# Two channel factors as single rows spread by TensorE, and HGRN's q in two parts around RG's first unit

**Trace summary.** The page is one execution under the profiler, slowest core; times in us unless marked ns, Lnnn a source line. Parts: engine busy times, 40 slices in busy tenths (PEclk is TensorE's granted clock), DMA queues, the critical chain, the costliest instruction groups (busy, mean ns, idle before and its releaser), DMA issues.

```text
span 254.7 us, 4523 instructions; the slowest of 8 cores (252.1 to 254.7 us)
## 1 busy us (share of the span) xinstructions
PE 246.2 (97%) x1560; PEld 165.9 (65%) x1560; DVE 115.9 (45%) x184; ACT 113.0 (44%) x176; POOL 18.0 (7%) x47
## 2 busy tenths in 40 slices
PE   5899999999999999999999999999999999999993
PEld 5688858877644456998888987854663333466662
DVE  0668468897988694299627058013150000000002
ACT  2596699964529648993321481720022221200001
POOL 3004710021221000000000010100000000000000
PEclk9999999999999999999999999999999999999999
DMA  6999999999999999999999989999999999999931
GB/s 138 306 322 313 340 331 338 366 328 301 309 336 339 350 335 321 315 315 349 336 338 341 288 273 309 349 287 318 340 328 350 325 331 324 321 331 345 333 141 41
DMA packets 22058, 78.98 MB, mean 310 GB/s; under 512 B 2578, under 2 KB 2834, under 8 KB 22036
## 3 DMA queue, kind: packets, MB, share of 16 engines
q1 hardware_dynamic: 22036, 78.69, 93.9%
HBM read 78.42 MB, written 0.26 MB: 309 GB/s over the span
## 4 chain that ended last, share of the span: by engine, by line
PE 67%; DMA 16%; SPq 14%; issue 1%; ACT 0%; DVE 0%; DVEq 0%; ACTq 0%
DMA arena<-in_wu 16%; PE pown L1174 14%; SPq L335 11%; PE pacc L1132 6%; PE pacc L1134 6%; PE pacc L1133 6%; PE pown L1147 3%; PE pacc L1174 3%; PE pacc L1194 2%; PE pown L1194 2%; SPq L339 2%; PE pacc L1289 2%; PE pacc L1332 2%; PE pacc L1333 2%; PE pacc L1334 2%; PE pown L1163 1%
## 5 line engine op out<-in xcount | busy, mean ns | idle before, releaser
L1174 PE MATMUL pown<-arena 128*64 128x512 f32 x128 | 28.8, 597 | 0.1
L1132 PE MATMUL pacc<-hhi,whi 128*128 128x512 f32 x72 | 28.8, 400 | 0.0
L1133 PE MATMUL pacc<-hlo,whi 128*128 128x512 f32 x72 | 28.1, 390 | 0.0
L1134 PE MATMUL pacc<-hhi,low 128*128 128x512 f32 x64 | 25.0, 390 | 0.0
L1083 DVE TENSOR_TENSOR arena<-pacc,gains 128x256 f32<-128x256 f32 x1 | 0.4, 425 | 53.5 <-ACT arena L708 53.5
L1194 PE MATMUL pacc<-arena 128*64 128x256 f32 x160 | 24.1, 380 | 0.2 <-DMA arena<-in_wu 0.2
L1174 PE MATMUL pown<-arena,hown 128*64 128x512 f32 x96 | 23.9, 601 | 0.0
L1194 PE MATMUL pc<-arena 128*64 128x256 f32 x128 | 19.1, 379 | 0.0
L1174 PEld LDWEIGHTS pown<-arena 128*64 128x64 f32 x128 | 8.7, 136 | 15.7 <-issue 15.7
L465 ACT ACTIVATE whi<-arena 128x1024 fp32r<-128x1024 f32 x13 | 13.5, 1052 | 10.7 <-PE pacc L1134 10.3
L758 DVE TENSOR_TENSOR low<-arena,whi 128x1024 fp32r<-128x1024 f32 x12 | 14.5, 1220 | 7.1 <-ACT whi L465 7.1
(11 more groups left out here) (294 smaller groups left out, 450.5 us busy)
## 6 DMA issues: line engine op xcount, KB each, us to landing
arena<-in_wu SPq DMA_DIRECT2D x136, 512.0 KB, 17.4
arena<-in_xw SPq DMA_DIRECT2D x7, 512.0 KB, 10.4
arena<-in_xs SPq DMA_DIRECT2D x4, 512.0 KB, 17.5
arena<-in_first_xw SPq DMA_DIRECT2D x1, 534.5 KB, 5.1
gains<-in_gains SPq DMA_DIRECT2D x1, 512.0 KB, 17.4
arena<-in_rgw SPq DMA_DIRECT2D x1, 256.0 KB, 16.1
out_y<-arena SPq DMA_DIRECT2D x2, 128.0 KB, 1.8
gains<-in_gain SPq DMA_DIRECT2D x2, 2.0 KB
```

Source lines behind the costliest of these rows:

```text
L1132: mm(bank, left[0], right[0], start=(k == 0), stop=False)
L1133: mm(bank, left[0], right[1], start=False, stop=False)
L1134: last = mm(bank, left[1], right[0], start=False, stop=(k == KT - 1))
L1174: last = mm(bank[OWN * half:OWN * half + OWN], tile, raw_tile(U)[:, 512 * half:512 * half + 512], start=(k == 0), stop=(k == n_k - 1))
```

**Old kernel.**

| what | value |
|---|---|
| median of 3 runs | 255.28 us (255.19 to 255.29) |
| the profiled execution, its own time | 256.26 us |
| its span, slowest core (all: 252.1 to 254.7) | 254.7 us |
| TensorE busy | 246.2 us, 97% of the span |
| VectorE, ScalarE busy | 115.9, 113.0 us |
| moved | 78.98 MB, mean 310 GB/s |
| queue q1's share of 16 DMA engines | 93.9% |
| chain that ended last | PE 67%, DMA 16%, SyncE's queue 14% |
| factors of norms 1 and 2 | one DMA, 512.0 KB |

**Computes.**

```python
h = rms_norm(x, ln_gains[l, 0])
proj = h @ w_in[l]        # (512, 1024) @ (1024, 7168)
(rg_x, sb_q, sb_k, sb_v, hg_q, hg_f, hg_i, hg_g,
 gate_a, gate_b, gate_c) = jnp.split(proj, split_points, axis=-1)
y_a = rg_lru(causal_depthwise_conv(rg_x, ...), ...)
y_b = stick_breaking_attention(sb_q, sb_k, sb_v)
y_c = hgrn2_branch(hg_q, hg_f, hg_i, hg_g, ...)
merged = (sigmoid(gate_a) * (y_a @ w_branch[l, 0]) + sigmoid(gate_b) * (y_b @ w_branch[l, 1])
          + sigmoid(gate_c) * (y_c @ w_branch[l, 2]))
x = x + rms_norm(merged @ w_out[l], ln_gains[l, 1])
h2 = rms_norm(x, ln_gains[l, 2])
m = jnp.square(jax.nn.relu(h2 @ w_up[l])) @ w_down[l]     # 1024 -> 4096 -> 1024
x = x + rms_norm(m, ln_gains[l, 3])
```

**Modification.** The order of the weights becomes: HGRN's q units 0 and 1, RG's unit 0, HGRN's q units 2 and 3, RG's units 1 and 2; TensorE follows it. The two factors come as rows (2 x 2 x 512) by ScalarE's queue, TensorE spreads them into PSUM, and VectorE copies them to SBUF. The idle products are 3 ahead of the spread and 3 behind. The first piece comes as two DMAs, x first, then the weights.

```diff
-PLAN = ([("full", 5, range(4)), ("own", 4, range(4)), ("full", 0, range(3)),
-         ("own", 1, range(4)), ("full", 0, range(3, 4)), ("own", 7, range(4))]
+PLAN = ([("full", 5, range(4)), ("own", 4, range(2)), ("full", 0, range(1)), ("own", 4, range(2, 4)),
+         ("full", 0, range(1, 3)), ("own", 1, range(4)), ("full", 0, range(3, 4)), ("own", 7, range(4))]
...
+HQ_UNITS = (U_HQ, U_HQ + 1, U_HQ + 3, U_HQ + 4)
...
-WARM = 8
+WARM = 3
...
-            sp.dma_start(arena[:, HEAD - N_PAR:HEAD + 1024], first_xw_in).then_inc(piece_there(0)[0], 16)
+            sp.dma_start(arena[:, HEAD - N_PAR:HEAD + 512], first_x_in).then_inc(piece_there(0)[0], 16)
+            sp.dma_start(raw_tile(0)[:, 0:512], first_w_in).then_inc(first_half, 16)
...
-            for U in (*FULL_UNITS[4:6], *range(U_HQ, FULL_UNITS[4]), *range(FULL_UNITS[6], U_G)):
+            for U in (FULL_UNITS[4], *HQ_UNITS[0:2], FULL_UNITS[5], *HQ_UNITS[2:4], *range(FULL_UNITS[6], U_G)):
                 load_unit(U)
...
-            sp.dma_start(gains[:, 0:2], gains_in).then_inc(gains_got, 16)
...
+            for half in range(2):
+                act.dma_start(gains[OWN * half:OWN * half + 1, 0:2], gains_in[half:half + 1]).then_inc(gains_got, 16)
             tables(EXP_LN_SET)
...
             act.wait_ge(const_ready, 1)
+            act.wait_ge(h_lo, 5)
...
-            copy_own(0, U_HQ)
+            copy_own(0, HQ_UNITS[-1])
...
-            dve.wait_ge(*piece_there(0))
+            dve.wait_ge(first_half, 16)
...
+                if k in (2, 3):
+                    dve.wait_ge(gains_got, 34)
+                    step(v.tensor_copy(gains[:, k - 2], pown[:, k - 2]))
...
-            dve.wait_ge(gains_got, 16)
...
-            def spread_gain3(bank):
+            def spread_gain(i, bank):
                 for half in range(2):
                     row = slice(OWN * half, OWN * half + 1)
-                    mm(bank[OWN * half:OWN * half + OWN], ones[row, 0:OWN], gains[row, 2], start=True, stop=True)
+                    last = mm(bank[OWN * half:OWN * half + OWN], ones[row, 0:OWN], gains[row, i], start=True, stop=True)
+                return last
...
             keep_busy(pside[:, 0:P], WARM)
+            pe.wait_ge(gains_got, 32)
+            for i in range(2):
+                spread_gain(i, pown[:, i]).then_inc(gains_got, 1)
+            keep_busy(pside[:, 0:P], WARM)
...
-            own_tile(0, U_HQ)
+            own_tile(0, HQ_UNITS, range(2))
             full_unit(1, 0)
+            own_tile(0, HQ_UNITS, range(2, 4))
```

More of the change, by code:

```diff
@@ L120, with trunk @@
 PLACES = landing_places()
-def trunk(nc, first_xw_in, xw_in, xs_in, wu, gains_in, gain3_in, rgw_in_, first_in, out):
+def trunk(nc, first_x_in, first_w_in, xw_in, xs_in, wu, gains_in, gain3_in, rgw_in_, first_in, out):
     with ExitStack() as ctx:
@@ L251, in trunk @@
         first_in_place = [sem(f"first_in_place{i}") for i in range(KT - 1)]
+        first_half = sem("first_half")
         xs_got = [sem(f"xs_got{i}") for i in range(4)]
@@ L544, in _, with copy_own @@
             split_hi(6)
-            def copy_own(i, U0):
-                act.wait_ge(unit_used, U0 + 4)
+            def copy_own(i, last_unit):
+                act.wait_ge(unit_used, last_unit + 1)
                 mark(a_.activation(psb[:, i], pown[:, i, 0:256], ACT.Identity, scale=rstd_twice), own_copied)
             forget_keys(0)
-            copy_own(0, U_HQ)
+            copy_own(0, HQ_UNITS[-1])
             forget_keys(1)
@@ L568, in _ @@
             level_exp(2)
-            copy_own(1, U_SQ)
+            copy_own(1, U_SQ + 3)
             act.wait_ge(const_ready, 2)
@@ L1139, in full_unit, with own_tile @@
                 last.then_inc(unit_used, 1)
-            def own_tile(bank, U0, mid=None):
-                for u in range(4):
-                    wait_unit(U0 + u)
+            def own_tile(bank, units, us=range(4), mid=None):
+                for u in us:
+                    wait_unit(units[u])
                     for kk in range(2):
@@ L1147, in own_tile @@
                             last = mm(pown[OWN * half:OWN * half + OWN, bank, 0:256], hown[:, 2 * u + kk],
-                                      raw_tile(U0 + u)[:, 512 * kk + 256 * half:512 * kk + 256 * half + 256],
+                                      raw_tile(units[u])[:, 512 * kk + 256 * half:512 * kk + 256 * half + 256],
                                       start=(u == 0 and kk == 0), stop=(u == 3 and kk == 1))
@@ L1374, in _ @@
             pe.wait_ge(h_lo, KT + 2)
-            own_tile(0, U_HQ)
+            own_tile(0, HQ_UNITS, range(2))
             full_unit(1, 0)
+            own_tile(0, HQ_UNITS, range(2, 4))
             full_unit(1, 1)
             full_unit(1, 2, lambda: turn_q(0))
-            own_tile(1, U_SQ)
+            own_tile(1, range(U_SQ, U_SQ + 4))
             level(0)
@@ L1383, in _ @@
             pe.wait_ge(own_copied, 1)
-            own_tile(0, U_G, lambda: turn_q(1))
+            own_tile(0, range(U_G, U_G + 4), mid=lambda: turn_q(1))
             level(2)
@@ L1450, in _ @@
             pe.wait_ge(gain3_got, 32)
-            spread_gain3(pacc[:, 0])
+            spread_gain(2, pacc[:, 0])
             keep_busy(pown[:, 1, 0:P], 2)
@@ L1527, in _build @@
     nc = bass.Bass("TRN2", target_bir_lowering=False, dynamic_dma_scratch_size=1024)
-    shapes = {"first_xw": (P, N_PAR + 1024), "xw": (KT - 1, P, 1024), "xs": (4, P, D),
-              "wu": (NU - BLOCKS_IN, P, 1024), "gains": (P, 2, 512), "gain3": (2, 512), "rgw": (P, 2, 4, OWN), "first": (2, S // OWN)}
+    shapes = {"first_x": (P, N_PAR + 512), "first_w": (P, 512), "xw": (KT - 1, P, 1024), "xs": (4, P, D),
+              "wu": (NU - BLOCKS_IN, P, 1024), "gains": (2, 2, 512), "gain3": (2, 512), "rgw": (P, 2, 4, OWN), "first": (2, S // OWN)}
     args = [nc.dram_tensor(f"in_{k}", s, F32, kind="ExternalInput").ap() for k, s in shapes.items()]
@@ L1557 @@
         axis=1))
-    gains = np.ascontiguousarray(np.repeat(a(ln_gains)[0, 1:3].reshape(2, 2, 1, 512), OWN, axis=2)
-                                 .reshape(2, P, 512).transpose(1, 0, 2))
+    gains = np.ascontiguousarray(a(ln_gains)[0, 1:3].reshape(2, 2, 512).transpose(1, 0, 2))
     gain3 = np.ascontiguousarray(a(ln_gains)[0, 3].reshape(2, 512))
@@ L1575 @@
         xs_tok = np.ascontiguousarray(padded.reshape(4, P, D))
-        maps.append({"in_first_xw": np.ascontiguousarray(np.concatenate((par, pieces[0, 0]), axis=1)),
+        maps.append({"in_first_x": np.ascontiguousarray(np.concatenate((par, x_t[0, 0]), axis=1)),
+                     "in_first_w": np.ascontiguousarray(w0[0, 0]),
                      "in_xw": np.ascontiguousarray(pieces.reshape(KT, P, 1024)[1:]), "in_xs": xs_tok,
```

**Effect.** Run time went up by 0.94%.

The changed kernel takes 257.83 us (median of 4 runs, 257.53 to 258.5) against 255.28 us (255.19 to 255.4): a ratio of 1.0094, 95% interval 1.0063 to 1.0124. Four sessions of measurements followed, each on another chip and each with the kernel before beside the changed ones. One of them had both kernels again and gave 258.37 against 255.73 us for the kernel before, a ratio of 1.0109 (1.0079 to 1.0138). In the other three the kernel before itself took 257.6 to 258.1 us, so times are compared by ratios within a session, never by microseconds across sessions. The ratios are formed over the runs of a session and are not the quotients of the medians printed beside them.

A forecast was written before the change was run, and what follows sets the result against it. The kernel was taken as bound twice, by TensorE and by transfers filling the DMA engines at about 330 GB/s. From 255.28 us, 0.7 for HGRN's q and 0.2 for the saved transfer, start 0, gave 254.4 us, range 253.5 to 255.4.

The forecast's parts named there:

- The start costs or gives little: Ahead of the first real products: starting near 9.5 us, twelve at the full clock end near 12.3; counted 0, 0.8 us either way.
- As before: At the start: the first twelve real products would end near 12.3 us, the same as in the kernel before.
- The 0.7 us for HGRN's q in two parts: HGRN's q tile, 4.40 us against 3.67 with weights there: splitting it around a 5.5 us full unit saves about 0.7 us.
- The saved 512 KB: Broadcast factors no longer moved: about 1.5 us of DMA time, mostly lengthening the dip at 145 to 150 us; counted 0.2 us.
- The named way to slower: At the start: rows land at 6 to 7 us, TensorE stays at half clock, 2 us are lost, time about 256.5 us.

**Why the prediction was wrong.**

Forecast were 254.4 us and a faster kernel; measured were 257.83 us against 255.28, a ratio of 1.0094 (1.0063 to 1.0124), and 1.0109 when repeated.

**The main cause of the measured time is that TensorE's real work starts later and at the half clock, because the spread runs ahead of it.** In the two sessions in which the kernel before took 255 us this is read from the traces of both kernels. In the median of the cores the first real product starts at 9.28 us instead of 6.73, and the thirteenth at 13.84 instead of 10.34. From there about 0.8 us of waits go away, which a later TensorE no longer has, and the remaining 2.5 us stay unchanged through the attention's q (55.23 against 52.69) and the spread of norm 3's factor (188.83 against 186.31) to a median span 2.3 us longer. The repeat shows the same, 2.8 us at norm 3 and 2.64 us in the time. The spread added alone to the kernel before gave 1.0050 (1.0024 to 1.0076) of its time, with the thirteenth product at 14.73 us; about 1.1 us of that were rows that landed later than in the change. With the spread taken out of the change the thirteenth product was back at 9.95 us. What the times do not show is that undoing the spread makes the changed kernel faster: without it the change took 1.0038 and 1.0075 of the time before, and the whole change 1.0094, 1.0109 and, in a session with a slower kernel before, 1.0039.

- **"The start costs or gives little" was the step that failed.** Its first half was right: real products at 9.28 us where 9.5 was forecast, the spread 3.68 us where 4 was. Its second half, that they then run at the full clock and the first twelve end near 12.3 us, was not: the first four took about 2.05 us, 1.17 in a kernel that has the full clock by then, and the twelve ended at 14.0 us in the median. The start, counted as 0, costs 3.5 us at the thirteenth product and 2.5 us from HGRN's q on. The spreading products have one row each. With products of 128 rows and 128 columns of weights for the same 3.7 us in their place, the full clock was there at the first real product on all eight cores and the thirteenth started at 11.30 us instead of 13.84; 0.8 of these 2.5 us are an earlier first product, since the products ahead of it also ran partly at the full clock, and 1.7 the real ones. Whether the rows, the columns or the number of the products count was not tried apart.
- **"As before" was read from one core.** The slowest core of the profiled execution began its thirteenth product at 12.28 us, the last of the eight; the others at 9.02 to 12.15. Measured from the median, even the forecast start would have cost 2 us.
- **The 0.7 us for HGRN's q in two parts did not come.** They were to come from giving the transfers time by putting a full unit between two halves of the tile. The stretch from HGRN's q to the attention's q is 20.79 us with the change and was 20.88 on the median core before; the slowest core had 21.18, and only two cores were over 21. The size was one core's, and one term was left out: where the undivided tile waits for nothing the stretch takes 20.42 us, on one core of the kernel before and on all eight with the spread added alone, so the division itself costs 0.37 us. Behind the late start the tile's weights are there anyway, and only this cost is left.
- **The new order costs something that was not looked for.** It issues RG's unit 1 two places later, and ScalarE rounds that unit before it can start HGRN's forget gate. In the change this is hidden, as ScalarE waits for the late TensorE there anyway. With the spread taken out, ScalarE waited 0.9 to 2.7 us on seven cores and TensorE then 0.6 to 2.3 us for GpSimd; with that unit's transfer issued second again, both waits went, and norm 3 was reached at 186.24 us instead of 187.79. The whole change reaches it at 188.83, so undoing the spread alone gives back only 1.0 us there, and the late unit's 1.5 us then show: the two costs overlap and do not add up. In the time even undoing both did not show, with a ratio of 1.0025 (0.9995 to 1.0055), as six cores then waited for the last weights. Undoing the spread alone took 1.0038 (1.0006 to 1.0070) and 1.0075 (1.0046 to 1.0103) of the time before, in sessions in which the kernel before took 258 us.
- **The saved 512 KB were counted as little, which the runs neither show nor rule out.** The reason given was a dip of the transfers at 145 to 150 us, 0.67 of the DMA engines' time, that takes the saving up. It too was one core's: two cores had 0.64 and 0.67 there before, the other six 0.90 to 0.99. With the change the median is 0.45, and 0.27 on the slowest core. Leaving the block out of the kernel without the spread moved the time by 0.2 us by the medians and 0.7 us by the ratios, both within the noise, so the 0.2 us counted for it cannot be seen.
- **The named way to slower had the right mechanism but the wrong condition.** It asked for rows that land at 6 to 7 us. They landed in time for the spread to start at about 4.4 us on six of eight cores, and the half clock lasted all the same.

Left open is how much of the time each of spread and order would cost alone where the kernel before takes 255 us, and why the repeat of the kernel without the spread came out at 1.0075. Its traces show waits for the norms of the rows and for the last weights beside the one for GpSimd, but no trace of the kernel before stands beside them under those conditions, and the sessions ran on different chips.

**What to carry to other kernels.**

When an engine is busy from its first real instruction to the last, work put ahead of that instruction is paid, less the later waits that it takes away (here 2.5 of 3.5 us stayed), and warm-up products may be replaced only by products that bring the full clock as well. Read the start of such a kernel on every core: here the full clock came at another moment on each, and the slowest core of the execution was the one on which it came last. A price read from the waits of one core is that core's, and the price of a remedy, here the 0.37 us of dividing a tile, belongs in the same sum. When the order of loads is changed, look for an engine that takes its work in order and touches the unit that now comes later, since its wait can surface 25 us on at a third engine.

**What the hardware showed that had not been expected.**

Four products of one row and 512 columns, 3.68 us in all, did not bring TensorE to the full clock, even between idle products: on 32 cores of four traces it came at 11 to 15 us, with TensorE occupied from 2.8 us on but for a short wait for the rows. With products of 128 rows and 128 columns of weights over the same time it was there by 9.5 us at the latest, on eight of eight cores. The kernel before, with 128-row products alone ahead, had it at 6 to 12 us, and at 11 us or later on five of 16 cores, all of which stood idle for 0.7 to 1.1 us ahead of their first real product; two more cores that stood idle there, for 1.1 and 1.4 us, had it at that product. The Trainium skill, page "TensorE: Matmul & The Clock Gate", Part 1, says that a monitor sets the clock to 1.2 or 2.4 GHz by how busy TensorE has been recently; the traces agree on the two levels (products of 128 rows and 512 columns start 1.85 or 0.91 us apart by fours). The single-row products filled the timeline, and the clock stayed at the lower level through them.

The moment of the full clock differs between the cores of one execution: before the change core 5 had it at its first real product at 6.18 us, while core 7 still ran its third four in 1.64 us at 10.80.
